# Second quarter of the first modulation: multiplied and summed by VectorE, turned into columns by TensorE

## The edit

VectorE multiplies quarter 1 by the latent condition and adds up its eight chunks in a sum of 128 x 512, and then does the same for the context condition. TensorE sums each over the partitions with a matmul against ones, which gives columns at once. The split of quarter 1, its 16 matmuls, its row copy and its turn are gone. Two of the eight steps of the context sum stand ahead of the second half of the latent modulation, six behind the latent chunks; the context part of the second half is formed behind them, and its columns are made by TensorE ahead of tile 3.

```diff
@@ ScalarE
-            act.wait_ge(cact_done, 2)
-            act.activation(CSPLIT[:, :, 0:2], CACT[:], ACT.Copy).then_inc(cact_done, 1)
...
-            act.wait_ge(s_adaq[1], 16)
-            for n in range(4):
-                act.activation(QHI[:, 2 * n:2 * n + 2, :], AQ[1][:, 2 * n:2 * n + 2, :], ACT.Copy).then_inc(x_copied, 1)
...
-            ada_row_copy(2, 1, 4)
             split_hi(A0, None, 0)
             for c in range(4):
                 lat_hi(c)
                 if c == 0:
                     split_hi(A0, None, 1)
-            ada_row_copy(3, 3, 5)
+            ada_row_copy(2, 3, 4)
@@ VectorE
-            for n in range(4):
-                v.wait_ge(x_copied, KC + n + 1)
-                k = slice(2 * n, 2 * n + 2)
-                v.tensor_tensor(QLOW[:, k, :], AQ[1][:, k, :], f(QHI[:, k, :]), ALU.subtract).then_inc(diag_done, 1)
+
+            def second_quarter(n, k0, k1):
+
+                for k in range(k0, k1):
+                    if k == 0:
+                        ins = v.tensor_scalar(AACC[n][:], AQ[1][:, k, :], CACT[:, k, n:n + 1], None, ALU.mult)
+                    else:
+                        ins = v.scalar_tensor_tensor(AACC[n][:], AQ[1][:, k, :], CACT[:, k, n:n + 1], AACC[n][:], ALU.mult, ALU.add)
+                    if k < KC - 1:
+                        link(ins)
+                    else:
+                        ins.then_inc(diag_done, 1)
+
+            v.wait_ge(cact_done, 2)
+            v.wait_ge(s_adaq[1], 16)
+            second_quarter(0, 0, KC)
...
             for half in range(2):
-                v.wait_ge(ada_mm, ADA0 if half else 3)
+                latent, context = first_modulation(half)
                 if half == 0:
+                    v.wait_ge(ada_mm, 3)
                     v.wait_ge(spread_mm, 2)
                     v.wait_ge(x_copied, KC)
-                first_modulation(half)
+                    latent()
+                    context()
+                    v.wait_ge(mod_done, 2)
+                else:
+                    second_quarter(1, 0, 2)
+                    v.wait_ge(ada_mm, ADA0 - 1)
+                    latent()
+                    v.wait_ge(mod_done, 3)
...
+            second_quarter(1, 2, KC)
             v.wait_ge(row_ss, 8)
             v.reciprocal(RSC[:, TT:6], RSC[:, TT:6]).then_inc(row_ss, 1)
+            v.wait_ge(ada_mm, ADA0)
+            context()
+            v.wait_ge(mod_done, 4)
@@ TensorE
-            pe.wait_ge(cact_done, 4)
-            for k in range(KC):
-                pe.wait_ge(x_copied, KC + k // 2 + 1)
-                pe.matmul(ada_row_bank(1)[0:4, :], CSPLIT[:, k, :], QHI[:, k, :], start=k == 0, stop=False)
-            for k in range(KC):
-                pe.wait_ge(diag_done, TT + k // 2 + 1)
-                mm = pe.matmul(ada_row_bank(1)[0:2, :], CSPLIT[:, k, 0:2], QLOW[:, k, :], start=False, stop=k == KC - 1)
-            mm.then_inc(ada_mm, 1)
             ada(3)

+            def second_columns(n):
+                pe.wait_ge(diag_done, TT + n + 1)
+                for b in range(4):
+                    mm = pe.matmul(ada_columns(1)[:, 2 * b:2 * b + 2], AACC[n][:, b * P:(b + 1) * P], ONES[:, 0:2], start=True, stop=True)
+                mm.then_inc(ada_mm, 1)
+
             def last_columns():
-                turn_row(2, 1)
-                turn_row(3, 3).then_inc(ada_mm, 1)
+                second_columns(0)
+                turn_row(2, 3).then_inc(ada_mm, 1)

             def turn_ctx(c):
                 if c == 0:
                     pe.wait_ge(x_scaled, 2)
+                elif c == 1:
+                    pe.wait_ge(mod_done, 4)
                 if c >= 2:
                     pe.wait_ge(u0_e, KC + c - 1)
...
                 if k == 0:
-                    pe.wait_ge(mod_done, 1)
+                    pe.wait_ge(mod_done, 2)
                     last_columns()
             for j in range(2, 4):
                 pe.wait_ge(lo_done, j + 1)
+                if j == 3:
+                    pe.wait_ge(mod_done, 3)
+                    second_columns(1)
                 for k in range(KC):
                     mm = lat_step(j, k)
```

More of the change, by code:

```diff
@@ L191, in build @@
         AROW = [at(f"ada_row{n}", 164 - 2 * n, [2, T]) for n in range(2)]
-        AROW += [at("ada_row2", 166, [4, T]), at("ada_row3", 204, [2, T])]
+        AROW += [at("ada_row2", 204, [2, T])]
         XTOK = at("x_tok", 104, [P, TT, D])
@@ L199, in build @@
         AACC = [at("ada_sum0", 156, [P, T]), at("ada_sum1", 158, [P, T]), at("ada_sum2", 204, [P, T])]
-        QHI, QLOW = at("ada_second_hi", 120, [P, KC, T], f32r), at("ada_second_lo", 136, [P, KC, T], f32r)
-        CSPLIT, SEL4 = at("c_act_split", 155.875, [P, KC, 4], f32r), at("row_pairs", 154.625, [4, 2])
         VROWS = at("vec_rows", 168, [NROWS, P])
@@ L343, in build @@
         x_t = sem("x_then_ctx_transposed")
-        x_copied = sem("x_copied_then_quarter_hi")
+        x_copied = sem("x_copied")
         row_ss = sem("row_sums")
         x_scaled = sem("ctx_scaled")
-        diag_done, mod_done = sem("rstd_diag_then_quarter_lo"), sem("mod0_done")
+        diag_done, mod_done = sem("rstd_diag_then_quarter_sums"), sem("mod0_done")
         ada_row = sem("ada_rows_copied")
@@ L442, in turned_ctx @@
             return bank(6 + c % 2, TC)
-        ADA0 = 6
+        ADA0 = 7
         def ada_row_bank(q):
@@ L836, in ada_row_copy @@
                 act.wait_ge(ada_mm, done)
-                act.activation(AROW[n][:], ada_row_bank(q)[0:4 if q == 1 else 2, :], ACT.Copy).then_inc(ada_row, 1)
+                act.activation(AROW[n][:], ada_row_bank(q)[0:2, :], ACT.Copy).then_inc(ada_row, 1)
             ada_row_copy(0, 0, 1)
             ada_row_copy(1, 2, 2)
-            act.wait_ge(s_adaq[1], 16)
-            for n in range(4):
-                act.activation(QHI[:, 2 * n:2 * n + 2, :], AQ[1][:, 2 * n:2 * n + 2, :], ACT.Copy).then_inc(x_copied, 1)
             def lat_hi(c):
@@ L1425, in _ @@
             v.wait_ge(ones_set, 4)
-            v.wait_ge(cact_done, 3)
-            v.tensor_tensor(CSPLIT[:, :, 2:4], CACT[:], f(CSPLIT[:, :, 0:2]), ALU.subtract).then_inc(cact_done, 1)
             v.wait_ge(s_t5, 48)
@@ L1437, in _ @@
                 v.tensor_scalar(DIAG[:, m, :], IDENT[:], RSC[:, m:m + 1], None, ALU.mult).then_inc(diag_done, 1)
-            link(v.tensor_tensor(SEL4[:], IDENT[0:4, 0:2], IDENT[0:4, 2:4], ALU.add))
             v.wait_ge(spread_mm, 1)
             v.tensor_copy(BROW[:], PB[:, 0:TOEP]).then_inc(bias_row, 1)
-            for n in range(4):
-                v.wait_ge(x_copied, KC + n + 1)
-                k = slice(2 * n, 2 * n + 2)
-                v.tensor_tensor(QLOW[:, k, :], AQ[1][:, k, :], f(QHI[:, k, :]), ALU.subtract).then_inc(diag_done, 1)
+            def second_quarter(n, k0, k1):
[11 more added lines that the diff above has]
+            second_quarter(0, 0, KC)
             b0, g0 = ROW["b_ada"], ROW["norm_g"]
@@ L1453, in first_modulation, with latent, context @@
                 bias = two(COLS[:, b0:b0 + 16])
-                v.tensor_tensor(two(ADAL[0][:, 0:16]), part[:, :, :, 0], bias, ALU.add)
-                link(v.tensor_tensor(two(ADAC[:]), part[:, :, :, 1], bias, ALU.add))
                 scales, weights = slice(KC + 4 * half, KC + 4 * half + 4), COLS[:, g0 + 4 * half:g0 + 4 * half + 4]
-                v.scalar_tensor_tensor(MULL[0][:, chunks], ADAL[0][:, scales], 1.0, weights, ALU.add, ALU.mult)
-                v.scalar_tensor_tensor(MULC[:, chunks], ADAC[:, scales], 1.0, weights, ALU.add, ALU.mult).then_inc(mod_done, 1)
-                v.wait_ge(mod_done, half + 1)
+                def latent():
+                    link(v.tensor_tensor(two(ADAL[0][:, 0:16]), part[:, :, :, 0], bias, ALU.add))
+                    v.scalar_tensor_tensor(MULL[0][:, chunks], ADAL[0][:, scales], 1.0, weights, ALU.add, ALU.mult).then_inc(mod_done, 1)
+                def context():
+                    link(v.tensor_tensor(two(ADAC[:]), part[:, :, :, 1], bias, ALU.add))
+                    v.scalar_tensor_tensor(MULC[:, chunks], ADAC[:, scales], 1.0, weights, ALU.add, ALU.mult).then_inc(mod_done, 1)
+                return latent, context
             def lat_e(c):
@@ L1464, in lat_e @@
                 elif c == 2:
-                    v.wait_ge(ada_row, 3)
+                    v.wait_ge(ada_row, 1)
                 v.scalar_tensor_tensor(u_stage(c), HT[:, c, :], MULL[0][:, c:c + 1], bank(3), ALU.mult, ALU.mult).then_inc(u0_e, 1)
@@ L2189, in turn_row @@
                     out, row = ada_columns(q)[:, 2 * b:2 * b + 2], AROW[n][:, b * P:(b + 1) * P]
[L2190 to L2193, removed]
+                    mm = pe.transpose(out, row, IDENT[0:2, 0:2])
                 return mm
```

## The computation

```python
act_lat = jax.nn.silu(c)
act_ctx = jax.nn.silu(c_ctx)
...
sh_l, sc_l, gt_l = ada_params(act_lat, w_ada[i], b_ada[i])   # split(cond @ w + b, 3)
u_lat = rms_norm(h_lat, norm_g[i]) * (1.0 + sc_l[:, None, :]) + sh_l[:, None, :]
sh_c, sc_c, gt_c = ada_params(act_ctx, w_ada[i], b_ada[i])
...
u_ctx = rms_norm(h_ctx, norm_g[i]) * (1.0 + sc_c) + sh_c
p_lat = u_lat @ w_in
...
p_ctx = u_ctx @ w_in[:, kv_lo:pe_hi]
```

## The kernel as it stood

| what | value |
|---|---|
| median of three runs | 1343.88 us |
| the profiled execution, its time | 1343.35 us |
| its span in the trace | 1341.2 us |
| TensorE busy | 1319.5 us, 98% |
| VectorE busy | 720.7 us, 54% |
| ScalarE busy | 606.8 us, 45% |
| GpSimd busy | 502.7 us, 37% |

### Profiler output for the unedited kernel

The page is one execution under the profiler, slowest core; times in us unless marked ns, Lnnn a source line. Parts: engine busy times, 40 slices in busy tenths (PEclk is TensorE's granted clock), DMA queues, the critical chain, the costliest instruction groups (busy, mean ns, idle before and its releaser), DMA issues.

```text
span 1341.2 us, 17951 instructions
## 1 busy us (share of the span) xinstructions
PE 1319.5 (98%) x6739; PEld 1099.4 (82%) x6739; DVE 720.7 (54%) x1037; ACT 606.8 (45%) x1000; POOL 502.7 (37%) x235
## 2 busy tenths in 40 slices
PE   8999999999999999999999999999999999999998
PEld 4688788889888888777789889888888888888887
DVE  2794877765745428678647325316446253352442
ACT  5554777734433444845655534533343132232321
POOL 0253011145632584412234334344654444444441
PEclk9999999999999999999999999999999999999999
DMA  9962001175322142311223222233333333333331
GB/s 344 324 210 75 1 22 32 50 247 179 107 66 63 45 159 80 93 48 48 62 63 95 79 78 78 78 94 94 94 95 104 100 94 94 94 94 98 105 94 63
DMA packets 206471, 135.71 MB, mean 101 GB/s; under 512 B 10154, under 2 KB 187931, under 8 KB 206412
## 3 DMA queue, kind: packets, MB, share of 16 engines
q1 hardware_dynamic: 206210, 134.86, 33.3%
q10 hardware_dynamic: 202, 0.06, 0.0%
HBM read 130.18 MB, written 4.72 MB: 101 GB/s over the span
## 4 chain that ended last, share of the span: by engine, by line
PE 85%; DVE 5%; ACT 4%; DMA 3%; issue 2%; POOL 1%; SPq 0%; DVEq 0%; ACTq 0%; POOLq 0%
PE psum L2126 26%; PE psum L2128 26%; PE psum L2127 26%; DMA w_raw<-in_fno_w_in 1%; POOL w_lo L686 1%; DMA ada_w<-in_w_ada 1%; PE psum L2182 1%; PE psum L2336 1%; PE psum L2575 1%; PE psum L2587 1%; DVE neg_max L1597 1%; ACT probs L949 1%; ACT w_hi L796 0%; ACT probs L944 0%; PE psum L2326 0%
## 5 line engine op out<-in xcount | busy, mean ns | idle before, releaser
L686 POOL TENSOR_TENSOR w_lo<-w_raw,w_hi 128x1024 fp32r<-128x1024 f32 x180 | 440.9, 2453 | 673.7 <-ACT w_hi L796 546.3
L2126 PE MATMUL psum<-u_hi,w_hi 128*128 128x512 f32 (+1 forms) x968 | 368.8, 381 | 2.0 <-ACT gated L1318 1.7
L2127 PE MATMUL psum<-u_lo,w_hi 128*128 128x512 f32 (+1 forms) x968 | 362.8, 375 | 0.0
L2128 PE MATMUL psum<-u_hi,w_lo 128*128 128x512 f32 (+1 forms) x968 | 362.7, 375 | 0.0
L796 ACT ACTIVATE w_hi<-w_raw 128x1024 fp32r<-128x1024 f32 x180 | 189.5, 1057 | 198.5 <-PE psum L2128 155.6
L2126 PEld LDWEIGHTS psum<-u_hi,w_hi 128*128 128x128 f32 x968 | 183.0, 189 | 38.0 <-issue 2.6
L2128 PEld LDWEIGHTS psum<-u_hi,w_lo 128*128 128x128 f32 x968 | 182.8, 189 | 33.0
L2127 PEld LDWEIGHTS psum<-u_lo,w_hi 128*128 128x128 f32 x968 | 183.0, 189 | 30.7 <-issue 0.2
L2126 PE MATMUL psum<-y_hi,w_hi 128*128 128x512 f32 x416 | 162.4, 390 | 1.4 <-DVE y_lo L1891 1.4
L2127 PE MATMUL psum<-y_lo,w_hi 128*128 128x512 f32 x416 | 161.9, 389 | 0.0
L2128 PE MATMUL psum<-y_hi,w_lo 128*128 128x512 f32 x416 | 161.8, 389 | 0.0
(11 more groups left out here) (472 smaller groups left out, 2196.8 us busy)
## 6 DMA issues: line engine op xcount, KB each, us to landing
w_raw<-in_w_in SPq DMA_DIRECT2D x52, 512.0 KB, 3.8
w_raw<-in_w_up SPq DMA_DIRECT2D x32, 512.0 KB, 4.0
w_raw<-in_w_down SPq DMA_DIRECT2D x32, 512.0 KB, 3.6
ada_back<-in_w_ada SPq DMA_DIRECT2D x7, 2048.0 KB, 11.2
w_raw<-in_fno_w_in SPq DMA_DIRECT2D x16, 512.0 KB, 3.7
ada_w<-in_w_ada SPq DMA_DIRECT2D x3, 2048.0 KB, 14.1
w_raw<-in_mla_w_in SPq DMA_DIRECT2D x11, 512.0 KB, 5.2
w_raw<-in_mla_w_out SPq DMA_DIRECT2D x8, 512.0 KB, 3.8
```

Source lines behind the costliest of these rows:

```text
L686: pool.tensor_tensor(WL[:, j, :], RAW[:, j % 2, :], f(WH[:, j, :]), ALU.subtract).then_inc(lo_done, 1)
L2126: pe.matmul(out, ah, bh, start=first, stop=False)
L2127: pe.matmul(out, ah, bl, start=False, stop=False)
L2128: return pe.matmul(out, al, bh, start=False, stop=last)
```

## Measured

Run time went up by 0.83%.

The kernel after takes 1355.34 us (median of four runs, 1354.34 to 1355.80) against 1345.12 us before in the same comparison: ratio 1.0083, 95% interval 1.0070 to 1.0096, that is slower by 0.7 to 1.0%. The direction was as forecast; the size was not: 1350.5 us with a range up to 1353.0 was forecast, and the measured time lies 2.3 us above the range. Of the 4.8 us between forecast and result 1.2 are not the change's: the forecast started from a kernel before of 1343.88 us, and in this comparison it took 1345.12.

A forecast was written before the change was run, and what follows sets the result against it. TensorE bounds the kernel, but VectorE's program order decides where three engines hand over work. Last context products start 6.8 us later, the start's 1.7 us gain already inside, nothing given back: 1350.5 us, range 1346.5 to 1353.0.

The forecast's parts named there:

- the context chain would be stretched: Before TensorE's last context products: added VectorE work delays them from about 69.4 to 76.2 us, 6.8 us lost, nothing given back.
- The single links: Between second sum and context chunks: scaling 2.2, fourth weight copy 1.05, its split 2.4, columns 1.1, next modulation 6.3 us.
- So the product starts near 40 instead of 41.7: 1.7 us gained: First product on TensorE: last quarter ends at 39, second weight split near 39.6, so it starts 1.7 us earlier.
- The six last steps of the second sum take 4.7: VectorE behind the latent chunks, which end near 49: six steps take 4.7 us, to 53.7.
- the context chain of eight chunks takes 8.3 us as before: Context chunks after the modulation: first starts near 68, eight take an unchanged 8.3 us, ending near 76.2.
- The sum: All links up to the last context chunk together: the context chain ends near 76.2 us instead of 69.0.
- The strongest way to the other side: Second sum's columns come early enough to hide the modulation, the start's 1.7 us survive: 1342.2 us; no separate chance given.

## Looking back

### Why the direction was right and the size was wrong

The main cause of the loss is the order of VectorE's program. The change put six steps of the context sum behind the latent chunks, and behind them a wait for columns that TensorE could only make after a chain of reciprocal, scaling, rounding and split. `modulation(0)`, 6.3 us of independent work (eight multiply-and-add steps for a later part of the modulation), stands behind that wait. It used to fill VectorE's time under TensorE's products; now VectorE was idle for 6.73 us and did it afterwards, with TensorE waiting. With `modulation(0)` moved ahead of the wait and nothing else, the kernel took 1348.25 us in place of 1355.34: 7.1 of the 10.2 us (6.7 by the losses against the kernel before in each comparison). In the traces 5.0 us of it are the order's, from the reciprocal to the first context chunk, and 1.1 us come from a shorter last quarter ahead of it, which the moved lines do not touch.

- **That the context chain would be stretched by the six steps, the columns and modulation(0), and that nothing behind gives it back: right.** The end of the context chunks moved by 11.46 us (69.00 to 80.46) and the span by 11.3. The single links came out as priced: columns 1.05 us for 1.1, `modulation(0)` 6.3 for 6.3, scaling, rounding and split 5.6 us for 5.7.
- **"So the product starts near 40 instead of 41.7: 1.7 us gained": wrong, and the first mis-sized term.** The last quarter's weights did come at 32.5 us, and the split of the second weight tile ended at 40.13. But TensorE had been idle for 3.1 us, its clock was granted at 0.50 from 32.5 to 36 us, and the quarter's 16 matmuls took 9.87 us, not the 7.03 taken from before, where small pieces of work had filled that time and the clock had been 1.00. The product started at 42.33 us: 0.6 us lost, not 1.7 gained; the latent chunks ended at 51.10 and not near 49. The wait for the weights was in the forecast; what idle time does to the clock was not. With matmuls added in that wait, and the other edits told below, the quarter took 7.03 us and the product started at 40.21. The Trainium skill, TensorE: Matmul & The Clock Gate, What's actually happening, describes a default state at 1.2 GHz that activity releases to 2.4 GHz. The trace agrees: 0.50 behind the idle 3.1 us, and 1.00 with 7.03 us where more matmuls filled that time.
- **"The six last steps of the second sum take 4.7": wrong, the second mis-sized term.** They took 6.74 us. The price came from the steps of `modulation(0)`, whose running sum lies in PSUM; these have the sum in SBUF, and the one that met a weight split on GpSimd lasted 2.81 us in place of 0.75. With the six steps gathered in PSUM, and nothing else changed, none lasted over 0.8 us under the same split; with the reciprocal moved ahead of them they met two splits, and two steps lasted 2.75 and 2.76 us. The Trainium skill, SBUF — State Buffer, SBUF: two separate sides, says that a VectorE instruction with two SBUF inputs and a GpSimd instruction that reads SBUF lock a shared pair of ports against each other for a whole instruction. The trace agrees: the step began 0.14 us after the split and ended 0.55 us after it.
- **That the context chain of eight chunks takes 8.3 us as before: nearly.** It took 8.9 us, with the clock at 0.54 until 75.7 us behind TensorE's 3.8 idle us; in the kernel with all the edits told below, where the clock stayed at 1.00, it took 7.9.
- **The sum.** The chain was forecast to end at 76.2 us and ended at 80.46, 4.3 later: 2.1 us from the latent chunks and 2.0 from the held step make up nearly all of it. The context chunks add 0.6 to 0.7. Against that, the stretch from the steps to the columns was 0.2 us shorter than forecast, and the first context chunk was put near 68 where the forecast's own terms (60.7, 0.5 and 6.3) give 67.5; columns to first chunk measured 7.0 us.
- **The strongest way to the other side, that modulation(0) stays hidden and 1342.2 us result: it did not happen, and hiding modulation(0) would not have been enough for it.** With `modulation(0)` moved ahead alone the kernel took 1348.25 us. With `modulation(0)` and the reciprocal moved ahead, the sum in PSUM and TensorE kept busy through its first wait the kernel took 1343.65 us, level with the 1343.85 of before. Even then the 1.5 us gained at the start (40.21 for 41.72) were used up again by VectorE.

The remaining 3 us or so do not come apart into separate savings. With the reciprocal moved ahead of the six steps as well the time was 1348.26 us, no better than with `modulation(0)` moved alone; once `modulation(0)` is ahead, VectorE's own row of work from the latent to the context chunks (8.69 us of steps and 6.3 of `modulation(0)`) sets the time, and only making that shorter and earlier helps. From there the sum in PSUM and three more matmuls in TensorE's first wait gave another 4.6 us (1348.26 to 1343.65). They were not run apart. In the two traces VectorE's steps are 3.3 us shorter and the latent chunks end 1.1 us earlier; how much of the 4.6 us belongs to each is open.

### What to carry to other kernels

Independent work on an in-order engine belongs in front of a wait, and when a change adds such a wait, the first question is what stands behind it in that engine's program and who needs it. Price a new instruction by one with the same operands in the same memories, and look at what GpSimd does at that moment. Where a change takes work from TensorE and leaves it waiting, ask what the clock will be in the next microseconds.

### What the runs showed of the hardware that was not expected

- 3.1 us of idle TensorE made the next 16 matmuls 2.84 us longer. How long the low level lasted differed between executions of nearly the same program: the same 16 matmuls took 9.87, 9.92, 8.71, 8.72 and 8.72 us in five kernels that had stood still for 3.1, 2.7, 3.0, 3.1 and 2.0 us first, so their time does not follow the length of the wait, and 7.03 in the two where the wait was filled.
- A VectorE step with both tensors in SBUF was held for a whole GpSimd instruction (2.81, 2.75 and 2.76 us for 0.75), one with its second tensor in PSUM was not (0.75), and neither was a final addition of a PSUM and an SBUF tile: in the kernel with all four edits it took 0.69 us at 53.70, under a split that ran from 52.31 to 54.72. GpSimd's own instruction was hardly slower for it (2.34 us alone, 2.40 beside the held step).
- A two-column scaling of VectorE took 2.05 us in the kernel before, beside a GpSimd split, and 0.17 us in the kernel after, beside none. How long such a row lasts says little of the work in it.
